# Gate slabs as one product of 512 columns per chunk, a bank to each tile, and x and the parameters loaded ahead of the first slab

## The edit

Tiles of the kind `gate` are multiplied like those of kind `x`: the high and low parts of the normalised input lie side by side in one buffer, one product of 512 columns takes both with the high weights, and a tile has a bank of its own. VectorE then reads such a tile in three operations instead of one. The queue of transfers sends x (in four parts) and the parameters before the first slab, and that slab in two halves with a semaphore each; TensorE does all eight transposes before the first slab's products, with 12 idle transposes ahead instead of 16; ScalarE and VectorE do the first high and low parts ahead of the squares. In the second block one statistic (`stat(True)`) and two steps after it come later in TensorE's order. The halves of the output are stored in another order.

```diff
-IDLE_TURNS = 16
+IDLE_TURNS = 12
...
-    WIDE = ("x",)
-    ALONE = ("x", "xs", "ba")
+    WIDE = ("x", "gate")
+    ALONE = ("x", "xs", "ba", "gate")
...
-        xg_hi = sb("xg_hi", KD * T, F32R)
-        xg_lo = sb("xg_lo", KD * T, F32R)
+        xg_both = sb("xg_both", 2 * KD * T, F32R)
...
+        def xg_pair(i):
+            return tl(xg_both, i, 2 * T)
+        def xg_hi(i):
+            return xg_pair(i)[:, 0:T]
+        def xg_lo(i):
+            return xg_pair(i)[:, T:2 * T]
...
-            for s in plan.slabs:
+            load_x(0)
+            eng.dma_start(par, params_d).then_inc(S["load_params"], 16)
+            for n in range(1, 4):
+                load_x(n)
+            s = plan.slabs[0]
+            for name, chunks in (("load_half", slice(0, KD // 2)), ("slab_in0", slice(KD // 2, KD))):
+                eng.dma_start(by_chunk(raw, s)[:, chunks, :], s.src.rearrange("(k p) c -> p k c", p=P)[:, chunks, :])\
+                    .then_inc(S[name], 16)
+            for s in plan.slabs[1:]:
...
-            for n, (b, half) in enumerate(Y_ORDER):
+            for b, half in ((0, 1), (0, 0), (1, 1), (1, 0)):
+                n = NB * b + half
                 eng.wait_ge(S["y_tile" if half else "y_early"], b + 1)
...
-                        mul(whole_bank(t), hi[:, k, c], hid_pair(act[2] + k0 + k), starts, False)
+                        mul(whole_bank(t), hi[:, k, c], (xg_pair if act is xg else hid_pair)(act[2] + k0 + k), starts, False)
...
-                if m >= 3:
-                    raw_chunk(plan.slabs[0], m - 3, (0, 1))
-            for k in range(KD - 3, KD):
+            for k in range(KD):
                 raw_chunk(plan.slabs[0], k, (0, 1))
...
                 def amid(i):
-                    if i == 2:
-                        stat(True)
...
                 def between(i):
-                    if i == 3:
+                    if i == 2:
+                        stat(True)
+                    if i == 4:
                         turn_b()
-                    if i == 4:
+                    if i == 5:
                         decay_rows()
...
-                for i in range(2 * m - 10, 2 * m - 8 if m < KD - 1 else KD):
-                    if i >= 0:
-                        act.wait_ge(S["xg_full"], i + 1)
-                        f(tl(xg_hi, i), tl(xg_full, i), ACT.Copy).then_inc(S["xg_hi"], 1)
+            for m in range(KD):
+                act.wait_ge(S["xg_full"], m + 1)
+                f(xg_hi(m), tl(xg_full, m), ACT.Copy).then_inc(S["xg_hi"], 1)
+            for m in range(4):
+                first_square(m)
+            split(1)
...
-                if 4 <= m < 7:
-                    add_square(m - 3)
...
+            for m in range(1, 4):
+                add_square(m)
             split(1)
...
-                                v.tensor_tensor(tl(gates, i - 24), ps, RSTD, ALU.mult).then_inc(S["gate_raw"], 1)
+                                bank = whole_bank(t)
+                                v.tensor_copy(tl(gates, i - 24), bank[:, T:2 * T]).then_inc(S["dve_step"], q.one("dve_step"))
+                                dve.wait_ge(S["dve_step"], q.sent["dve_step"])
+                                v.tensor_tensor(tl(gates, i - 24), tl(gates, i - 24), bank[:, 0:T], ALU.add)\
+                                    .then_inc(S["dve_step"], q.one("dve_step"))
+                                dve.wait_ge(S["dve_step"], q.sent["dve_step"])
+                                v.tensor_tensor(tl(gates, i - 24), tl(gates, i - 24), RSTD, ALU.mult).then_inc(S["gate_raw"], 1)
```

More of the change, by code:

```diff
@@ L363 @@
 SEMS = [
-    "load_consts", "load_rest", "load_params", "load_x0", "load_x1", "load_x2", "load_x3", "load_pos", "load_rows", "load_lru", "stored",
+    "load_consts", "load_rest", "load_params", "load_half", "load_x0", "load_x1", "load_x2", "load_x3", "load_pos", "load_rows", "load_lru", "stored",
     "slab_in0", "slab_in1", "slab_in2",
@@ L523, in hid_lo @@
             return hid_pair(i)[:, T:2 * T]
+        def xg_pair(i):
[4 more added lines that the diff above has]
+            return xg_pair(i)[:, T:2 * T]
         def xg_parts(i):
-            return tl(xg_hi, i), tl(xg_lo, i)
+            return xg_hi(i), xg_lo(i)
         def hid_parts(first=0):
@@ L627, in _, with load_x @@
             eng.dma_start(cst[:, 0:EARLY], consts_d[:, 0:EARLY]).then_inc(S["load_consts"], 16)
-            for s in plan.slabs:
+            def load_x(n):
+                cols = slice(n * 2 * P, (n + 1) * 2 * P)
+                eng.dma_start(x_in.rearrange("p (b d) -> p b d", b=NB)[:, :, cols],
+                              w["x"][0].rearrange("(b p) d -> p b d", p=P)[:, :, cols]).then_inc(S[f"load_x{n}"], 16)
+            load_x(0)
[7 more added lines that the diff above has]
+            for s in plan.slabs[1:]:
                 if s.n >= SLOTS:
@@ L635, in _ @@
                     .then_inc(S[f"slab_in{s.n % SLOTS}"], 16)
[L636 to L641, removed]
                 if s.n == 2:
@@ L743, in low_tile @@
                     if plan.kinds[t] in plan.WIDE:
-                        mm = mul(ps, lo[:, k, c], hid_hi(act[2] + k0 + k), False, ends)
+                        mm = mul(ps, lo[:, k, c], act[0](k0 + k)[0], False, ends)
                         continue
@@ L800, in raw_chunk @@
             def raw_chunk(s, k, tiles):
-                if q.due(f"slab_in{s.n}", 16):
-                    pe.wait_ge(S[f"slab_in{s.n}"], 16)
+                name = "load_half" if k < KD // 2 else "slab_in0"
+                if q.due(name, 16):
+                    pe.wait_ge(S[name], 16)
                 if q.due("xg_full", k + 1):
@@ L1363, in prep @@
                 if square_gain:
-                    f(tl(xg_hi, m), tl(xt, m), ACT.Copy, scale=gain(m)).then_inc(S["xg_hi"], 1)
+                    f(xg_hi(m), tl(xt, m), ACT.Copy, scale=gain(m)).then_inc(S["xg_hi"], 1)
                 for n in range(2 if square_gain else 1):
@@ L1861, in x_low @@
                 dve.wait_ge(S["xg_hi"], q.next("xg_hi"))
-                stt(tl(xg_lo, m), tl(xt, m), gain(m), tl(xg_hi, m).bitcast(F32), ALU.mult, ALU.subtract)\
+                stt(xg_lo(m), tl(xt, m), gain(m), xg_hi(m).bitcast(F32), ALU.mult, ALU.subtract)\
                     .then_inc(S["xg_lo"], 1)
@@ L1975, in _ @@
                 v.tensor_copy(tl(xt, m), turned(m)).then_inc(S["x_tile"], 1)
-                if 4 <= m < 7:
-                    add_square(m - 3)
             for m in range(KD):
                 dve.wait_ge(S["xg_hi"], q.next("xg_hi"))
-                v.tensor_tensor(tl(xg_lo, m), tl(xg_full, m), tl(xg_hi, m).bitcast(F32), ALU.subtract).then_inc(S["xg_lo"], 1)
+                v.tensor_tensor(xg_lo(m), tl(xg_full, m), xg_hi(m).bitcast(F32), ALU.subtract).then_inc(S["xg_lo"], 1)
+            for m in range(1, 4):
+                add_square(m)
             split(1)
```

## What the kernel has to compute

```python
D_MODEL, SEQ, DEPTH = 1024, 256, 2
IN_COLS = 3 * DIL_WIDTH + 3 * SB_WIDTH + N_BRANCHES * D_MODEL   # the last 2048: gates

def rms_norm(x, gain):
    xf = x.astype(jnp.float32)
    xf = xf * lax.rsqrt(jnp.mean(xf * xf, axis=-1, keepdims=True) + NORM_EPS)
    return (xf * gain.astype(jnp.float32)).astype(x.dtype)

def reference(x, positions, norm_mix, w_in, b_gate, ...):
    x = first_block(x, positions, norm_mix, w_in, b_gate, ...)      # 2 layers
    return second_block(x, norm_mix_w_2, w_in_2, ...)               # 1 layer: rmsnorm, w_in, ...
```

## Where the time went without the edit

| what | value |
|---|---|
| time, median of 3 | 1071.48 us (1071.18 to 1072.99) |
| profiled execution | 1072.76 us, span 1071.0 us |
| TensorE products, busy | 1056.9 us (99%) |
| VectorE, busy | 719.9 us (67%) |
| ScalarE, busy | 572.8 us (53%) |
| GpSimd, busy | 284.8 us (27%) |
| DMA queue 1, share of 16 engines | 52.0% |
| chain that ended last, share of TensorE | 87% |
| granted TensorE clock | 0.997 |

### One profiled run, no edit

How to read it: one execution, slowest core, us unless ns; L and a number is a source line. 1 busy time by engine, 2 the same in 40 slices (tenths; PEclk the granted TensorE clock), 3 DMA queues, 4 the chain that set the end, 5 groups by cost and what they waited for, 6 DMA issues and landing times.

```text
span 1071.0 us, 20022 instructions
## 1 busy us (share of the span) xinstructions
PE 1056.9 (99%) x8402; PEld 1004.5 (94%) x8402; DVE 719.9 (67%) x1217; ACT 572.8 (53%) x791; POOL 284.8 (27%) x179
## 2 busy tenths in 40 slices
PE   8999999999999999999999999999999999999997
PEld 7999998999999899999999989998999999999996
DVE  4752239797677775322788867877887779666763
ACT  5545466655354554455765534556557865343443
POOL 0286675200000138665740000004400034101020
PEclk9999999999999999999999999999999999999999
DMA  8644454465753665343455566446333157663741
GB/s 279 213 158 142 139 182 163 164 204 160 226 196 113 203 212 182 118 158 123 156 194 186 170 209 220 132 148 217 110 107 103 60 178 224 186 207 125 250 168 39
DMA packets 169689, 180.11 MB, mean 168 GB/s; under 512 B 4224, under 2 KB 166400, under 8 KB 169472
## 3 DMA queue, kind: packets, MB, share of 16 engines
q1 hardware_dynamic: 169600, 178.84, 52.0%
HBM read 177.78 MB, written 1.05 MB: 167 GB/s over the span
## 4 chain that ended last, share of the span: by engine, by line
PE 87%; DVE 4%; ACT 3%; issue 3%; POOL 2%; DMA 1%; SPq 0%; POOLq 0%; ACTq 0%; DVEq 0%
PE psum L670 86%; DVE sb_w_lo L1856 1%; ACT sb_scratch L1321 1%; ACT sb_w_hi L1321 1%; POOL sb_w_lo L2609 1%; POOL sb_rs L2625 1%; PE psum L898 1%; DMA sb_scratch<-in_x 1%; DVE sb_xg_lo L1840 1%; DVE psum L1840 1%; DVE sb_scratch L1840 0%; ACT L1321 0%; POOL sb_scratch L2649 0%; DVE sb_hid_both L1931 0%; PE psum L819 0%
## 5 line engine op out<-in xcount | busy, mean ns | idle before, releaser
L1321 ACT ACTIVATE sb_w_hi<-sb_raw 128x2048 fp32r<-128x2048 f32 (+3 forms) x185 | 318.2, 1724 | 174.9 <-PE psum L670 110.9
L670 PE MATMUL psum<-sb_xg_hi,sb_w_hi 128*128 128x256 f32 x1656 | 411.2, 286 | 0.0
L670 PE MATMUL psum<-sb_xg_lo,sb_w_hi 128*128 128x256 f32 x1656 | 406.2, 283 | 0.0
L1856 DVE TENSOR_TENSOR sb_w_lo<-sb_raw,sb_w_hi 128x2048 fp32r<-128x2048 f32 (+3 forms) x150 | 305.5, 2039 | 109.6 <-ACT sb_w_hi L1321 108.8
L670 PEld LDWEIGHTS psum<-sb_xg_hi,sb_w_hi 128*128 128x128 f32 x1656 | 316.4, 191 | 3.2 <-DVE sb_xg_lo L1840 0.7
L670 PEld LDWEIGHTS psum<-sb_xg_lo,sb_w_hi 128*128 128x128 f32 x1656 | 316.7, 191 | 0.3
L670 PE MATMUL psum<-sb_xg_hi,sb_w_lo 128*128 128x256 f32 x1656 | 233.3, 283 | 0.0
L670 PEld LDWEIGHTS psum<-sb_xg_hi,sb_w_lo 128*128 128x128 f32 x1656 | 213.5, 191 | 0.5
L670 PE MATMUL psum<-sb_hid_both,sb_w_hi 128*128 128x512 f32 (+1 forms) x912 | 211.0, 365 | 0.3
L2609 POOL TENSOR_TENSOR sb_w_lo<-sb_raw,sb_w_hi 128x2048 fp32r<-128x2048 f32 (+1 forms) x34 | 156.1, 4596 | 109.4 <-ACT sb_w_hi L1321 100.8
L670 PEld LDWEIGHTS psum<-sb_hid_both,sb_w_hi 128*128 128x128 f32 x912 | 151.4, 192 | 20.9 <-issue 0.8
(11 more groups left out here) (172 smaller groups left out, 991.1 us busy)
## 6 DMA issues: line engine op xcount, KB each, us to landing
sb_raw<-in_w_in SPq DMA_DIRECT2D x52, 1024.0 KB, 5.2
sb_raw<-in_w_up SPq DMA_DIRECT2D x44, 1024.0 KB, 5.1
sb_raw<-in_w_ff SPq DMA_DIRECT2D x21, 1024.0 KB, 5.6
sb_raw<-in_w_down SPq DMA_DIRECT2D x16, 768.0 KB, 4.7
sb_raw<-in_w_down SPq DMA_DIRECT2D x16, 640.0 KB, 4.4
sb_raw<-in_w_out SPq DMA_DIRECT2D x8, 1024.0 KB, 5.2
sb_raw<-in_w_ff SPq DMA_DIRECT2D x8, 768.0 KB, 4.6
sb_raw<-in_w_ff SPq DMA_DIRECT2D x8, 640.0 KB, 4.5
```

The lines of the kernel that those rows point to most:

```text
L670: return nc.tensor.matmul(ps, lhsT, rhs, start=start, stop=stop, skip_group_check=True)
L1321: return nc.scalar.activation(out_, in_, func, **kw)
L1856: v.tensor_tensor(part(w_lo, s), part(raw, s), part(w_hi, s).bitcast(F32), ALU.subtract)\
```

## Forecast, written ahead of the run

TensorE was taken to bound the kernel, busy for 99% of the span. Gate products 2.6, head 3.8, statistic 0.9 and stores 0.3 sum to 7.6 us off 1071.5: 1063.8 us predicted, range 1060.3 to 1067.8.

## Timing with the edit

The edit cost 2.3% of the run time.

The changed kernel took 1096.51 us (median, 1094.41 to 1099.11) beside 1071.33 us for the kernel before: ratio 1.0233, 95% interval 1.0219 to 1.0247. It is 25 us slower, where 7.6 us less had been forecast.

The account below looks back on a forecast made before the run.

Parts of the forecast that it names:

- what bounds the kernel: Whole kernel: TensorE sets the end, busy for 99% of the span; time comes off only where its work or waits shrink.
- what the products give: Gate products of both layers: 512-column products take 0.23 us instead of 0.24 us a pair, about 2.6 us less, at most 3.5.
- VectorE's idle gaps of 3 to 8 us: Gate slabs: VectorE's three operations a gate tile instead of one, an extra 0.9 us a tile, fit in its gaps.
- the head: Start of the kernel, before the first split product: with x loaded ahead of the first slab, products end 3.8 us earlier.
- a gate tile's PSUM bank is safe: Gate slabs: the bank is kept until VectorE's third operation, but is wanted only three tiles (8.6 us) later.
- The rival with the slower kernel: Gate slabs: late reading behind score masks, TensorE waits 0.7 us in each of 16, head gives 1 us: 1076 us; slower 0.02.
- the moved statistic of the second block: Second block: the statistic's product, waiting 1.1 us for GpSimd's sums, is issued a quarter tile later: 0.9 us less.
- the order of the stores: End of the kernel: the order of the last stores gives perhaps 0.3 us.

## Afterwards

### Why the prediction was wrong

**Right: what bounds the kernel and what the products give.** TensorE sets the end: it is busy for 99% of the span before and 97% after. One product of 512 columns in place of two of 256 was forecast to save 0.01 us a pair, 2.6 us in all. Eight of them took 1.84 us in the changed kernel against 1.92 us for the eight pairs before: 0.08 us x 32 tiles, 2.6 us.

**Wrong, and the main cause: that VectorE's idle gaps of 3 to 8 us hold the extra 0.9 us a gate tile.** The prediction counted VectorE's idle time and put the price of a delay at nothing; it did not ask which engine is active in those gaps. The two extra operations on each gate tile make VectorE scale the attention's probabilities later, and the scale then overlaps GpSimd's subtraction of a weight slab (4.6 us). Such a VectorE instruction, with all its tensors in SBUF, was held until GpSimd's ended: the second scale of a slab took 4.57 us instead of 0.49 us, TensorE waited 2.95 us for it three times in each layer (17.7 us), and at four of those six waits its clock was granted at 0.5 for a stretch (1.2 GHz), for 1.35 to 2.7 us more each. Two waits of 0.90 us for a gate tile, whose own third operation was held, come on top. In the profiled execution the two gate stretches grew by 26.0 us, the head gave 3.2 us, the second block 0.9 us and the stores 0.3 us: 21.6 us more.

Shown by adding the delay alone: with narrow products and the old banks, two copies of 0.42 us that nothing reads, ahead of each gate read, made 1095.1 us of 1070.6. Shown from the other side: with the scales ahead of the gate tiles and the third gate operation reading PSUM, the same amount of work took 1078.9 us instead of 1096.5, with every scale at 0.49 us (the reading from PSUM alone gave 1094.5 us); and with GpSimd's subtractions in the gate slabs moved to VectorE, which then had more to do, 1080.6 us.

**Wrong: that a gate tile's PSUM bank is safe because it is wanted only three tiles (8.6 us) later.** The distance is right, but VectorE reads a pair of tiles only behind the score masks of the next slab, for which TensorE has to make the scores first. With the scales put ahead of the gate tiles the bank was free 1.33 us too late, six times: 8 us. The rival with the slower kernel had named the masks, and waits of 0.7 us a slab that make 1076 us, but it priced the bank: in the changed kernel TensorE's waits on the bank are 1.8 us in all, and those on the scales 17.7 us.

**Mis-sized: the head, for which 3.8 us were forecast.** With x loaded first, the changed kernel's trace has 3.16 us (first split product at 16.97 us instead of 20.13). But TensorE now idles in the head between arrivals of x and of the slab, and in other executions of kernels with the same head its full-precision products ran partly at half clock. The timeline of the kernel with only the gate part undone:

```profile
10.04 7.17 PE L688 MATMUL psum<-sb_scratch,sb_raw 128*128 128x256 f32 x32 [1.03 <-DMA sb_raw<-in_w_in]
```

And of the changed kernel with the third gate operation read from PSUM, its head being the same:

```profile
11.11 9.64 PE L688 MATMUL psum<-sb_scratch,sb_raw 128*128 128x256 f32 x32 [0.51 <-DMA sb_raw<-in_w_in]
```

The 32 products take 7.17 us in the one and 9.64 us in the other, and the first split product starts at 16.86 and at 20.40 us. In the five other profiles with this head it starts at 16.97, 17.02, 18.09, 18.75 and 18.81 us. So the head gives between 3.3 us and nothing, 2.0 us on average of the seven, against the one profile of the kernel before. With the gate part undone and the second block as before, head and stores together gave 0.18% (0.09 to 0.27%), 1.9 us. Whether fewer idle transposes ahead (12 instead of 16) or the gaps bring the dip was not tried.

**Not there, and perhaps of the other sign: the moved statistic of the second block, for which 0.9 us were forecast.** It removed waits of 1.15 and 0.90 us and made one of 2.7 to 3.0 us further down the same chain. With the gate part undone, putting the statistic back made 1069.3 us of 1070.6, 0.14% by two ratios whose intervals overlap. The changed kernel's own profile does show 0.9 us less in the second block, but that is luck: 0.54 us more up to the end of its input projection, and 1.5 us less because a stretch at half clock that the kernel before has there is missing. In four of the six profiles with the moves the new wait brings a half-clock stretch of its own, and the second block is 0.6 to 1.0 us longer than before.

**About right: the order of the stores, 0.3 us.** From the last product to the end the changed kernel takes 6.27 us instead of 6.59.

### What to carry to other kernels

An engine's idle time is room for new work only where nothing that it shares is taken: before adding VectorE work, look up when GpSimd runs, and which VectorE instructions behind the addition have all their tensors in SBUF. Here the margin was 0.97 us a slab, and the addition 1.8 us. An instruction in the timeline that lasts many times its siblings and ends with one of GpSimd's is held, not slow; move it ahead, or feed it from PSUM. And price a wait of 3 us on TensorE by its clock as well: here it cost up to 2.7 us more.

### What the runs showed of the hardware that was not expected

- A delay of 1.8 us a slab on an engine that was idle for 33% of the span cost 24.5 us in all: a scale that starts 0.37 us behind GpSimd's subtraction is held for 4.1 us (4.57 less 0.49), six times. The one ahead of it, which was to run for 0.27 us more when GpSimd began, hardly touched GpSimd's instruction: 4.66 us, 4.62 us without. Where VectorE's subtraction of two SBUF tensors was to run for 0.82 us more, GpSimd's took 5.32 us.
- A VectorE instruction with one SBUF and one PSUM input was never held: 420 to 423 ns over all 32 additions of the changed kernel, beside 424 to 4687 ns for its form with two SBUF inputs.
- Not every wait of 2.95 us lowers the clock: in layer 0 only the last of three did, in layer 1 all three. The wait of 3.04 us in the second block was also followed by a half-clock stretch, in which its products of 256 columns took 2.70 instead of 2.08 us for sixteen. And in the kernel before the clock was granted at 0.5 at 864 us, with no wait of TensorE over 0.15 us in the 45 us ahead.
